# A value program's start regrouped, and a projection quarter of the first recurrence head in two halves

## The chip, the cores and the metric

One core of one Trainium2 chip runs the whole kernel. The metric is the time of one execution on the device in microseconds (us); a kernel's time is the median of its runs.

## What is computed

The reference is a decoder block on 1024 tokens of width 1024, all in float32. The parts that the change touches, cut to what matters:

```python
h = rmsnorm(x, mix_norm)                  # x * rsqrt(mean(x*x) + EPS) * gain
proj = h @ w_in                           # 1024 x 7168, split into hq, hf, hi, hg, rq, rk, rv, ...
# four recurrence heads of width 128, chunks of 64 tokens
qf = silu(hq); log_f = log(lb + (1 - lb) * sigmoid(hf)); k = 1 - exp(log_f)
o = scores(qf, k, decay) @ v + (qf * exp(b)) @ state
new_state = exp(b_last) * state + (k * exp(b_last - b)).T @ v
```

Four retention heads, gates, a mixture of 32 experts, a per-layer input embedding and a last norm follow.

## The kernel before

Every engine has its own instruction stream, written out by hand, and the streams meet only at semaphores (`wait_ge` and `then_inc`). A matrix product in float32 is made as three products of fp32r parts: each operand is split into a high part (a cast, ScalarE) and a low part (raw minus high, VectorE), and high x high, high x low and low x high are added up in PSUM.

**The value program** (`normalised_values`, line 227) runs first. It normalises x in 8 tiles of 128 tokens, turns each tile on TensorE into `turned` (eight transposes of 128x128, in two halves of four), splits the turned tile into `hT_hi` (`high`, line 319) and `hT_lo` (`low`, line 378), and multiplies with three blocks of 512 columns of `w_in` (`products`, lines 435 to 437). The weights of a block come in four quarters of two k-steps each (128x1024 elements), each cast by ScalarE (line 302) and subtracted by VectorE (line 359); `w_lo` lies where `w_raw` lay. Each k-step of `products` has three matmuls of 512 columns. For the first tile:

- SyncE issues the loads of x's first tile, the gain row, the identity, the first weight quarter, x's second tile, the other three quarters, and then the rest. The gain row and the identity count up one semaphore, `consts`.
- ScalarE: square with a sum (line 308), root (line 313), cast of weight quarter 0, the two halves of the turned tile, quarters 1 to 3, then square and root of tile 1.
- VectorE waits for both constants, then mean (line 364), reciprocal (line 367), the two scaling halves (line 371), low part of quarter 0, low parts of the two turned halves, low parts of quarters 1 to 3, then tile 1's scaling.
- TensorE waits for both constants, then transposes (line 420), then the products of tile 0; they wait for the low part of each turned half and each weight quarter.

**The recurrence heads** (`hgrn_heads`, line 470) follow after a barrier. A head is two projections of 128 rows by 1024 tokens (`piece`: a quarter of one is a half of the tokens by four of the eight k-steps, 12 matmuls of 512 columns, lines 718 to 720), seven levels of pair products (`pair`, line 741) with masks and scalings on VectorE between them, the turning of the keys (`keys`, line 750), their copy to SBUF (ScalarE, line 592), the state updates (`updates`, line 763), the chain of 15 states on VectorE (`states`, line 666), and the outputs (`output`, lines 780 and 784). The pieces of the next head's projections are put between the steps of this one. Heads 1 to 3 have one piece between keys and updates and one between updates and output. Head 0 starts one piece early (`early = 1`), so its last piece, the last quarter of head 1's q projection, comes between keys and updates, and nothing stands between updates and output:

```python
keys(i, 1)
next_piece(early + 6)
updates(i, 0)
updates(i, 1)
next_piece(early + 7)
output(i, 0)
```

`output(i, 0)` waits for 8 states, `output(i, 1)` for 15. The end of a projection block counts up `projected`, for which ScalarE's `gates_q` (line 566) and the cast into the freed weight slot (line 219) wait.

Later programs (retention, gates, merge, experts, end) are the same in both kernels. Between the first part and the second stands a barrier at which the semaphores of the first are cleared.

## Time and profile before

| | us |
|---|---|
| median of 3 runs | 1443.58 |
| lowest and highest of them | 1440.26, 1446.2 |
| the profiled execution's own time | 1441.37 |
| its span, first to last instruction | 1439.5 |
| TensorE (PE) busy in the span | 1390.9 (97%) |
| VectorE, ScalarE busy | 898.5 (62%), 646.2 (45%) |

The profile gives the instructions of one execution with start, length and, where an engine sat idle before one, the idle time and what released it. PE is TensorE, PEld its weight load, DVE VectorE, ACT ScalarE, SPq SyncE's DMA queue. A matmul of 512 columns is listed with a length that overlaps the next one; the distance from start to start is what it costs.

### The profile page before, as it was taken

The numbers are of one execution on the slowest core, as the hardware profiler recorded it, in microseconds if no ns is written. First come the engines' busy times: TensorE is split into PE (matmuls) and PEld (weight loads), VectorE is DVE, ScalarE is ACT, GpSimd is POOL, SyncE is SP. The second block draws the span as 40 slices with busy tenths as digits, with TensorE's granted clock in tenths as the row PEclk, the third lists the DMA queues.
The fourth block names the chain that finished last, engine by engine and source line by source line (L and its number), as shares of the span: only waits on it lengthen the run. The fifth ranks groups of instructions, "written<-read, shape, count | busy, mean of one in ns | idle before, by whom it ended". The sixth has DMA issues, their size and how long they took to land. (4 is left out here: it accounts for less than half of the span.)

```text
span 1439.5 us, 19074 instructions
## 1 busy us (share of the span) xinstructions
PE 1390.9 (97%) x7705; PEld 1160.5 (81%) x7705; DVE 898.5 (62%) x1188; ACT 646.2 (45%) x833; POOL 76.0 (5%) x71
## 2 busy tenths in 40 slices
PE   7999999999999999999999999996999999999998
PEld 5888778887888788878878889985788888877886
DVE  5510266658887476655563443347699999989574
ACT  5410222213333333333351112245588888888664
POOL 0000000000000000000000000002122212211000
PEclk9999999999999999999999999997899999999999
DMA  6200111015443621233344337314999999996231
GB/s 250 88 1 1 51 31 31 16 31 165 125 127 97 263 59 51 67 104 101 117 149 117 102 103 250 139 59 161 369 361 381 394 386 387 385 374 250 105 139 49
DMA packets 114089, 231.60 MB, mean 161 GB/s; under 512 B 13776, under 2 KB 73808, under 8 KB 99408
## 3 DMA queue, kind: packets, MB, share of 16 engines
q1 hardware_dynamic: 103456, 209.11, 41.1%
q0 software_dynamic: 9248, 16.80, 3.1%
q10 hardware_dynamic: 1296, 4.46, 0.8%
q8 instruction: 62, 1.02, 0.3%
q14 instruction: 27, 0.22, 0.0%
HBM read 200.97 MB, written 41.94 MB: 169 GB/s over the span
## 5 line engine op out<-in xcount | busy, mean ns | idle before, releaser
L1653 DVE TENSOR_TENSOR two_chunk_lo<-two_chunk_raw,two_hi 128x2048 fp32r<-128x2048 f32 x96 | 217.1, 2286 | 18.9 <-ACT two_hi L1649 18.9
L1649 ACT CAST two_hi<-two_chunk_raw 128x2048 fp32r<-128x2048 f32 x96 | 180.8, 1916 | 5.1 <-DMA two_chunk_raw<-w_e 4.6
L2876 PE MATMUL two_banks<-two_hi,two_xT_hi 128*128 128x512 f32 x256 | 104.3, 408 | 2.8 <-DVE two_xT_lo L2069 2.3
L2878 PE MATMUL two_banks<-two_hi,two_xT_lo 128*128 128x512 f32 x256 | 101.8, 398 | 0.0
L2877 PE MATMUL two_banks<-two_chunk_lo,two_xT_hi 128*128 128x512 f32 x256 | 101.7, 397 | 0.0
L1345 ACT CAST mix_w_hi<-mix_w_raw 128x512 fp32r<-128x512 f32 x72 | 44.7, 621 | 104.3 <-DVE mix_w_raw L1449 57.2
L1454 DVE TENSOR_TENSOR mix_w_lo<-mix_w_raw,mix_w_hi 128x512 fp32r<-128x512 f32 x72 | 49.6, 689 | 47.5 <-ACT mix_w_hi L1345 47.0
L435 PE MATMUL vals_sums<-vals_w_hi,mix_hT_hi 128*128 128x512 f32 x192 | 76.3, 397 | 2.1 <-DVE mix_hT_lo L378 2.1
L2742 PE MATMUL two_banks<-mix_y_hi,mix_w_hi 128*128 128x512 f32 x192 | 75.5, 393 | 2.1 <-PEq L146 2.1
L1566 PE MATMUL front_sums<-two_T_hi,mix_w_hi 128*128 128x512 f32 x192 | 75.3, 392 | 1.2 <-issue 1.2
L436 PE MATMUL vals_sums<-vals_w_lo,mix_hT_hi 128*128 128x512 f32 x192 | 75.5, 393 | 0.0
L437 PE MATMUL vals_sums<-vals_w_hi,mix_hT_lo 128*128 128x512 f32 x192 | 75.4, 392 | 0.0
L2743 PE MATMUL two_banks<-mix_y_lo,mix_w_hi 128*128 128x512 f32 x192 | 75.3, 392 | 0.0
L2744 PE MATMUL two_banks<-mix_y_hi,mix_w_lo 128*128 128x512 f32 x192 | 75.3, 392 | 0.0
L1568 PE MATMUL front_sums<-two_T_hi,mix_w_lo 128*128 128x512 f32 x192 | 74.9, 390 | 0.0
L1567 PE MATMUL front_sums<-two_T_lo,mix_w_hi 128*128 128x512 f32 x192 | 74.7, 389 | 0.0
L718 PE MATMUL front_sums<-mix_hT_hi,mix_w_hi 128*128 128x512 f32 x160 | 65.6, 410 | 1.1 <-PEq L156 1.1
L176 PE MATMUL front_sums<-mix_hT_hi,mix_w_hi 128*128 128x512 f32 x160 | 65.1, 407 | 1.4 <-DVE reten_state L985 1.4
L2758 PE MATMUL two_banks<-two_wo_hi,two_m_hi 128*128 128x256 f32 (+1 forms) x192 | 63.3, 329 | 0.0
L178 PE MATMUL front_sums<-mix_hT_hi,mix_w_lo 128*128 128x512 f32 x160 | 62.8, 393 | 0.0
L177 PE MATMUL front_sums<-mix_hT_lo,mix_w_hi 128*128 128x512 f32 x160 | 62.8, 392 | 0.0
L720 PE MATMUL front_sums<-mix_hT_hi,mix_w_lo 128*128 128x512 f32 x160 | 62.6, 391 | 0.0
(353 smaller groups left out, 3347.0 us busy)
## 6 DMA issues: line engine op xcount, KB each, us to landing
two_chunk_raw<-w_e SPq DMA_DIRECT2D x102, 1024.0 KB
mix_w_raw<-w_in SPq DMA_DIRECT2D x44, 512.0 KB, 3.9
quarter_sums<-two_T_buf_lo SPq DMA_DIRECT2D x32, 256.0 KB, 2.4
sigs<-two_staged SPq DMA_DIRECT2D x8, 1024.0 KB, 5.0
two_sig<-sigs SPq DMA_DIRECT2D x16, 512.0 KB, 4.5
two_r<-results SPq DMA_DIRECT2D x16, 512.0 KB, 4.9
vals_w_raw<-w_in SPq DMA_DIRECT2D x12, 512.0 KB, 8.7
heads_values<-x SPq DMA_DIRECT2D x8, 512.0 KB, 11.0
```

The source lines that it names most:

```text
L435: nc.tensor.matmul(sums[:, g % 4, :], sh, wh, start=(k == 0), stop=False)
L436: nc.tensor.matmul(sums[:, g % 4, :], sh, wl, start=False, stop=False)
L437: mm = nc.tensor.matmul(sums[:, g % 4, :], sl, wh, start=False, stop=(k == KT - 1))
L1566: nc.tensor.matmul(bank(i), wh[:, k], mh[:, k], start=(i < 4 and k == 0), stop=False, skip_group_check=True)
L1649: self.nc.scalar.copy(self.high(n)[:], self.raw(n)[:]).then_inc(self.hi_ok, 1)
L1653: self.nc.vector.tensor_tensor(self.low(n)[:], self.raw(n)[:], self.high(n)[:].bitcast(F32), ALU.subtract).then_inc(self.lo_ok, 1)
L2742: nc.tensor.matmul(sums, hi[:, k], yh, start=(k == 0), stop=False)
L2743: nc.tensor.matmul(sums, hi[:, k], yl, start=False, stop=False)
L2744: mm = nc.tensor.matmul(sums, lo[:, k], yh, start=False, stop=(k == kt - 1))
L2876: nc.tensor.matmul(sums, xT_hi[u][:, k, :], hi[:, cols], start=(k == 0), stop=False)
L2877: nc.tensor.matmul(sums, xT_hi[u][:, k, :], lo[:, cols], start=False, stop=False)
L2878: mm = nc.tensor.matmul(sums, xT_lo[u][:, k, :], hi[:, cols], start=False, stop=(k == last))
```

## The change

Four edits in the value program and one in head 0. ScalarE runs a square root on a one-element-wide tile, set to 1 by VectorE, before the first square. The semaphore of the constants is parted: the identity is waited for by TensorE alone, the gain row by VectorE ahead of the first scaling. Weight quarter 0 is split into its k-steps, each with a cast and a subtraction of its own; on ScalarE and VectorE the first turned half goes ahead of them and the second turned half behind them; TensorE waits for k-step 0 and k-step 1 apart. In head 0 the last piece is run as two halves of six matmuls, one where the piece was, one between updates and output. Four semaphores more are in use.

```diff
@@ -243,7 +243,9 @@
         sums = m.ps("sums", [P, 4, W])
         x_in = [m.sem(f"x_in{t}") for t in range(TT)]
         w_in = [m.sem(f"w_in{n}") for n in range(QUARTERS)]
-        consts = m.sem("consts")
+        gain_in, ident_in, warmed = m.sem("gain_in"), m.sem("ident_in"), m.sem("warmed")
+        warm = m.sb("warm", [P, 1])
+        step_hi_ok, step_lo_ok = m.sem("step_hi_ok"), m.sem("step_lo_ok")
         summed, mean_ok, rooted, rstd_ok = m.sem("summed"), m.sem("mean_ok"), m.sem("rooted"), m.sem("rstd_ok")
         scaled, turned_ok, hT_hi_ok, hT_lo_ok = m.sem("scaled"), m.sem("turned_ok"), m.sem("hT_hi_ok"), m.sem("hT_lo_ok")
         w_hi_ok, w_lo_ok, full = m.sem("w_hi_ok"), m.sem("w_lo_ok"), m.sem("full")
@@ -276,8 +278,8 @@
                 sp.dma_start(w_raw[:, b % 2, quarter(n), :], src).then_inc(w_in[n], 16)
 
             load_x(0)
-            sp.dma_start(gain_row[:], dram["mix_norm_row"].to_broadcast([P, D])).then_inc(consts, 16)
-            sp.dma_start(ident[:], dram["ident"]).then_inc(consts, 16)
+            sp.dma_start(gain_row[:], dram["mix_norm_row"].to_broadcast([P, D])).then_inc(gain_in, 16)
+            sp.dma_start(ident[:], dram["ident"]).then_inc(ident_in, 16)
             load_w(0, 0)
             load_x(1)
             for n in range(1, QUARTERS):
@@ -301,6 +303,13 @@
                     act.wait_ge(full, TT)
                 nc.scalar.copy(w_hi[:, b % 2, quarter(n), :], w_raw[:, b % 2, quarter(n), :]).then_inc(w_hi_ok, 1)
 
+            def first_step():
+                act.wait_ge(w_in[0], 16)
+                nc.scalar.copy(w_hi[:, 0, 0, :], w_raw[:, 0, 0, :]).then_inc(step_hi_ok, 1)
+
+            def second_step():
+                nc.scalar.copy(w_hi[:, 0, 1, :], w_raw[:, 0, 1, :]).then_inc(w_hi_ok, 1)
+
             def square(t):
                 act.wait_ge(x_in[t], 16)
                 if t:
@@ -312,8 +321,8 @@
                 act.wait_ge(mean_ok, t + 1)
                 nc.scalar.activation(stat[:, 2, t:t + 1], stat[:, 1, t:t + 1], ACT.Sqrt).then_inc(rooted, 1)
 
-            def high(t):
-                for half in range(2):
+            def high(t, halves=(0, 1)):
+                for half in halves:
                     act.wait_ge(turned_ok, 2 * t + half + 1)
                     ks = slice(4 * half, 4 * half + 4)
                     nc.scalar.copy(hT_hi[:, ks, t * P:(t + 1) * P], turned[:, t % 2, ks, :]).then_inc(hT_hi_ok, 1)
@@ -323,10 +332,14 @@
                 col = b * W
                 nc.scalar.copy(values[:, t, col:col + W], sums[:, group(b, t) % 4, :]).then_inc(stored[0], 1)
 
+            act.wait_ge(warmed, 1)
+            nc.scalar.activation(warm[:], warm[:], ACT.Sqrt).then_inc(warmed, 1)
             square(0)
             root(0)
-            weights(0, 0)
-            high(0)
+            high(0, (0,))
+            first_step()
+            second_step()
+            high(0, (1,))
             for n in range(1, QUARTERS):
                 weights(0, n)
             square(1)
@@ -366,13 +379,25 @@
                 dve.wait_ge(rooted, t + 1)
                 nc.vector.reciprocal(stat[:, 3, t:t + 1], stat[:, 2, t:t + 1]).then_inc(rstd_ok, 1)
                 dve.wait_ge(rstd_ok, t + 1)
+                if t == 0:
+                    dve.wait_ge(gain_in, 16)
                 for half in range(2):
                     cols = slice(half * HALF, (half + 1) * HALF)
                     nc.vector.scalar_tensor_tensor(out=x(t)[:, cols], in0=x(t)[:, cols], scalar=stat[:, 3, t:t + 1],
                                                    in1=gain_row[:, cols], op0=ALU.mult, op1=ALU.mult).then_inc(scaled, 1)
 
-            def low(t):
-                for half in range(2):
+            def first_step():
+                dve.wait_ge(step_hi_ok, 1)
+                nc.vector.tensor_tensor(w_lo[:, 0, 0, :], w_raw[:, 0, 0, :], w_hi[:, 0, 0, :].bitcast(F32),
+                                        ALU.subtract).then_inc(step_lo_ok, 1)
+
+            def second_step():
+                dve.wait_ge(w_hi_ok, 1)
+                nc.vector.tensor_tensor(w_lo[:, 0, 1, :], w_raw[:, 0, 1, :], w_hi[:, 0, 1, :].bitcast(F32),
+                                        ALU.subtract).then_inc(w_lo_ok, 1)
+
+            def low(t, halves=(0, 1)):
+                for half in halves:
                     dve.wait_ge(hT_hi_ok, 2 * t + half + 1)
                     ks = slice(4 * half, 4 * half + 4)
                     nc.vector.tensor_tensor(hT_lo[:, ks, t * P:(t + 1) * P], turned[:, t % 2, ks, :],
@@ -383,10 +408,12 @@
                 col = b * W
                 nc.vector.tensor_copy(values[:, t, col:col + W], sums[:, group(b, t) % 4, :]).then_inc(stored[1], 1)
 
-            dve.wait_ge(consts, 32)
+            nc.vector.memset(warm[:], 1.0).then_inc(warmed, 1)
             scale(0)
-            weights(0, 0)
-            low(0)
+            low(0, (0,))
+            first_step()
+            second_step()
+            low(0, (1,))
             for n in range(1, QUARTERS):
                 weights(0, n)
             scale(1)
@@ -428,7 +455,11 @@
                         turn(halfway)
                     if k % 4 == 0 and b == 0:
                         pe.wait_ge(hT_lo_ok, 2 * t + k // 4 + 1)
-                    if k % KQ == 0 and t == 0:
+                    if g == 0 and k == 0:
+                        pe.wait_ge(step_lo_ok, 1)
+                    elif g == 0 and k == 1:
+                        pe.wait_ge(w_lo_ok, 1)
+                    elif k % KQ == 0 and t == 0:
                         pe.wait_ge(w_lo_ok, 4 * b + k // KQ + 1)
                     sh, sl = hT_hi[:, k, t * P:(t + 1) * P], hT_lo[:, k, t * P:(t + 1) * P]
                     wh, wl = w_hi[:, b % 2, k, :], w_lo[:, b % 2, k, :]
@@ -437,7 +468,7 @@
                     mm = nc.tensor.matmul(sums[:, g % 4, :], sl, wh, start=False, stop=(k == KT - 1))
                 mm.then_inc(full, 1)
 
-            pe.wait_ge(consts, 32)
+            pe.wait_ge(ident_in, 16)
             turn(0)
             products(0, 0)
             turn(1)
@@ -699,10 +730,11 @@
 
         @block.tensor
         def _(pe):
-            def piece(i, u, n):
+            def piece(i, u, n, steps=(0, 1, 2, 3)):
+
 
                 half, part = PIECES[n]
-                if n == 0:
+                if n == 0 and steps[0] == 0:
                     pe.wait_ge(ring.lo_ok, 2 * i + u + 1)
                     if i and u == 0:
                         pe.wait_ge(sig, 3 * i - 1)
@@ -712,13 +744,13 @@
                         pe.wait_ge(out_stored, 2 * (i - 1))
                 cols = slice(half * HALF, (half + 1) * HALF)
                 out = sums[:, 1 - u, half, :]
-                for k in range(4 * part, 4 * part + 4):
+                for k in [4 * part + step for step in steps]:
                     wh, wl = ring.hi[:, u, k, :], ring.lo[:, u, k, :]
                     hh, hl = kept["hT_hi"][:, k, cols], kept["hT_lo"][:, k, cols]
                     nc.tensor.matmul(out, wh, hh, start=(k == 0), stop=False)
                     nc.tensor.matmul(out, wh, hl, start=False, stop=False)
                     mm = nc.tensor.matmul(out, wl, hh, start=False, stop=(k == KT - 1))
-                if n == len(PIECES) - 1:
+                if n == len(PIECES) - 1 and steps[-1] == 3:
                     mm.then_inc(projected, 1)
 
             def chunk(t, c):
@@ -804,10 +836,16 @@
                     next_piece(early + n - 1)
                 keys(i, 0)
                 keys(i, 1)
-                next_piece(early + 6)
+                if early:
+                    piece(1, 1, 3, (0, 1))
+                else:
+                    next_piece(6)
                 updates(i, 0)
                 updates(i, 1)
-                next_piece(early + 7)
+                if early:
+                    piece(1, 1, 3, (2, 3))
+                else:
+                    next_piece(7)
                 output(i, 0)
                 output(i, 1)
 
```

## Rows read from the trace of the kernel before

**Rows 1.** The page, first part: busy us, share of the span, instructions

```profile
PE 1390.9 (97%) x7705; PEld 1160.5 (81%) x7705; DVE 898.5 (62%) x1188; ACT 646.2 (45%) x833; POOL 76.0 (5%) x71
```

**Rows 2.** Waits of PE: us in total, times, longest

```profile
PE front_sums L780 <- DVE hgrn_state L666: 2.9, 2, 2.3
...
PE two_banks L2742 <- PEq L146: 2.1, 1, 2.1
```

**Rows 3.** Timeline of the start: start us, us, engine, line, operation

```profile
0.72 1.28 ACT L308 ACT_TABLE_LOAD   x1 [0.72 <-PEq L3150]
...
5.88 1.28 ACT L313 ACT_TABLE_LOAD   x1
6.66 0.15 DVE L364 TENSOR_SCALAR vals_stat<-vals_stat 128x1 f32<-128x1 f32 x1 [6.66 <-DMA kept_ident<-ident]
...
7.62 1.41 DVE L371 SCALAR_TENSOR_TENSOR heads_values<-heads_values,vals_stat,vals_gain_row 128x512 f32<-128x512 f32 x2
...
8.51 1.94 PE L420 MATMUL front_sums<-kept_ident,heads_values 128*128 128x128 f32 x8 [8.51 <-DVE heads_values L371]
8.67 1.04 ACT L302 CAST vals_w_hi<-vals_w_raw 128x1024 fp32r<-128x1024 f32 x1 [1.29 <-DMA vals_w_raw<-w_in]
9.64 0.59 ACT L319 CAST mix_hT_hi<-front_sums 128x512 fp32r<-128x512 f32 x1
...
10.90 1.28 DVE L378 TENSOR_TENSOR mix_hT_lo<-front_sums,mix_hT_hi 128x512 fp32r<-128x512 f32 x2
11.35 1.05 ACT L302 CAST vals_w_hi<-vals_w_raw 128x1024 fp32r<-128x1024 f32 x1 [0.27 <-DMA vals_w_raw<-w_in]
...
11.63 0.79 PE L435 MATMUL vals_sums<-vals_w_hi,mix_hT_hi 128*128 128x512 f32 x1 [1.18 <-DVE mix_hT_lo L378]
```

**Rows 4.** DMA issues of the first 20 us: KB each, us to landing

```profile
vals_gain_row<-mix_norm_row SPq DMA_DIRECT2D x1, 512.0 KB, 4.4
```

**Rows 5.** Timeline, the third tile's mean and scaling on DVE

```profile
21.74 0.15 DVE L364 TENSOR_SCALAR vals_stat<-vals_stat 128x1 f32<-128x1 f32 x1 [0.24 <-ACT mix_w_raw L308]
...
22.36 1.42 DVE L371 SCALAR_TENSOR_TENSOR heads_values<-heads_values,vals_stat,vals_gain_row 128x512 f32<-128x512 f32 x2
```

**Rows 6.** The page, fifth part: half-sized casts and subtractions (mean ns behind the bar)

```profile
L1345 ACT CAST mix_w_hi<-mix_w_raw 128x512 fp32r<-128x512 f32 x72 | 44.7, 621 | 104.3 <-DVE mix_w_raw L1449 57.2
L1454 DVE TENSOR_TENSOR mix_w_lo<-mix_w_raw,mix_w_hi 128x512 fp32r<-128x512 f32 x72 | 49.6, 689 | 47.5 <-ACT mix_w_hi L1345 47.0
```

**Rows 7.** Timeline of PE in the first tile's products

```profile
14.36 0.63 PE L435 MATMUL vals_sums<-vals_w_hi,mix_hT_hi 128*128 128x512 f32 x1
...
15.50 0.40 PE L435 MATMUL vals_sums<-vals_w_hi,mix_hT_hi 128*128 128x512 f32 x1
...
18.95 1.03 PE L420 MATMUL front_sums<-kept_ident,heads_values 128*128 128x128 f32 x8
```

**Rows 8.** Windows: length, busy us of PE, PEld, DVE, ACT, POOL, granted clock, DMA

```profile
11.60:15.20 3.60, 3.57 (x8) 2.81 (x9) 3.10 (x4) 3.00 (x4) 0.00 (x0) 1.00 1.05 409
742.40:745.85 3.45, 3.45 (x10) 2.67 (x9) 3.31 (x3) 3.45 (x5) 0.00 (x0) 0.51 0.91 286
```

**Rows 9.** Timeline of head 0, from its keys to its outputs

```profile
203.23 1.07 ACT L592 COPY hgrn_k_tok<-hgrn_turned 128x512 f32<-128x512 f32 x2 [7.49 <-PE hgrn_turned L750]
...
203.83 1.22 DVE L223 TENSOR_TENSOR mix_w_lo<-mix_w_raw,mix_w_hi 128x1024 fp32r<-128x1024 f32 x1
...
206.29 1.16 PE L763 MATMUL hgrn_pairs<-heads_values,hgrn_k_tok 64*128 64x128 f32 x16
206.40 1.02 ACT L566 ACTIVATE hgrn_sig_q<-front_sums 128x1024 f32<-128x1024 f32 x1 [2.10 <-PE front_sums L720]
...
207.50 3.03 DVE L666 SCALAR_TENSOR_TENSOR hgrn_state<-hgrn_state,hgrn_totals,hgrn_pairs 128x128 f32<-128x128 f32 x8 [2.46 <-PE hgrn_pairs L763]
...
210.68 1.09 PE L780 MATMUL front_sums<-hgrn_state,hgrn_q_scaled 128*64 128x128 f32 x16 [2.34 <-DVE hgrn_state L666]
...
213.34 1.09 PE L780 MATMUL front_sums<-hgrn_state,hgrn_q_scaled 128*64 128x128 f32 x16 [0.54 <-DVE hgrn_state L666]
```

## The prediction

> **What bounds the kernel now.** I read the page first: TensorE is busy for 97% of the span [rows 1], so a part of the change is worth what it takes out of TensorE's idle or low-clock time, and nothing else. The list of waits of TensorE then shows where it idles. The two places that the change touches are the start (first matmul only at 8.51 us [rows 3]) and head 0's outputs, behind the chain of states: 2.9 us in two waits, the longest 2.3 [rows 2]. Between the two, no wait of TensorE is listed from the first tile's end to the barrier in front of the heads. The timeline gives both places step by step; for the clock I compare distances between matmuls with the granted clock of the windows.
>
> **The start, edit by edit.** The chain is: square, mean, root, reciprocal, scaling, transposes, cast, low part, first product. Two things lie in it that the change takes out. A second table load of 1.28 us stands behind the square at 5.88, and the mean starts at 6.66, released by the identity's landing [rows 3]. With a square root first, its table comes at 0.72 in place of the first one, over by 2.0; x lands only at about 4.7, so load and warm-up are covered by 2.7 us, and nothing waits for the warm-up but the square behind it. That this table also serves squares and casts is seen in the third tile: from its mean at 21.74 to its scaling at 22.36 are 0.62 us, with no load between [rows 5]. So tile 0's mean can start at 5.9 and the scaling at 5.9 + 0.62 = 6.5 where it starts at 7.62: 1.1 us earlier. The gain row is issued ahead of the identity on the same queue and takes 4.4 us to land [rows 4]; the identity is there at 6.65. Were the gain row no sooner there than that, the scaling would wait 0.1 us for it; I take nothing. The identity is needed at 7.4, with 0.7 in hand.
>
> Transposes: 8.51 - 1.1 = 7.4; the first four take half of 1.94, done by 8.5. The casts are regrouped because weight quarter 0 lands late (cast at 8.67 after a wait for the DMA [rows 3]). Half-sized casts cost 0.62 and half-sized subtractions 0.69 [rows 6]; a turned half costs 0.59 on ScalarE and 1.28 / 2 = 0.64 on VectorE [rows 3]. ScalarE: first turned half 8.5 to 9.1, k-step 0 to 9.7, k-step 1 to 10.3, second half to 10.9, and then free before quarter 1 lands (11.35). VectorE: low half 9.1 to 9.8, k-step 0 (9.7) to 10.5, k-step 1 to 11.2, second low half to 11.8. TensorE can start at 10.6 instead of 11.63: **1.0 us earlier**. The split costs 0.2 us more on ScalarE (2 x 0.62 against 1.04) and about as much on VectorE; both lie in time in which these engines would wait for quarter 1. Queues: SyncE's next load waits for the first cast's count, which comes at 10.3 instead of 9.7. What stands behind it are weights of the second block, not needed for tens of us: zero.
>
> Two k-steps are 6 matmuls, 2.7 us at the rate seen (11.63 to 14.36 [rows 3, 7]). From 10.6 they would end at 13.2 or 13.3, but k-step 2 needs quarter 1: cast from 11.35 to 12.4 on a transfer that does not move, subtraction 1.22 more, so 13.7. This is what is late next, and it takes back 0.4: k-step 2 comes at 13.7 instead of 14.36, **0.66 us earlier**.
>
> What that is worth depends on the clock. Up to 14.36 the matmuls stand 0.43 to 0.45 us apart, and from 15.50 to 18.95 there are 15 in 3.45 us, 0.23 each [rows 7]: 512 columns at the low level (1.2 GHz) and then at the high one (2.4 GHz). The window 11.60:15.20 has a granted clock of 1.00 all the same, while the window 742.40:745.85, where the same distances stand, has 0.51 [rows 8]; at the start I go by the distances. If the rise stays at 15.3, the lead of 0.66 is 1.5 matmuls, worth 1.5 x 0.23 = 0.35. If it comes earlier by the 1.0 us by which the products start earlier, 1.4 matmuls are done by 14.3 and the other 16.6 take 3.8: the group ends at 18.1 for 18.95, 0.85 earlier. I take the middle, **0.6**: both ends are this near, and no row says which. Then tile 1 must be turned. Its scaling follows quarter 3's subtraction on VectorE, which ends at about 12.4 + 3 x 1.3 = 16.3, so the scaled halves come at 17.6 and 18.3 whatever TensorE does; transposes from 18.1 or 18.4 on find them. From there the cast and low part follow TensorE, and the lead is kept.
>
> The Trainium skill ("TensorE: Matmul & The Clock Gate", Part 1, the HAM clock gate) says that the clock gate runs by a free-running counter, which does not start with the kernel. By it the rise is not tied to the first matmul; the part would be worth 0.35 in an execution with the same phase, and any other amount in others.
>
> **Head 0.** Today the piece ends with its 12th matmul at about 206.2, the updates start at 206.29, and the chain of states starts at 207.50, when VectorE has been free since 203.83 + 1.22 = 205.05 [rows 9]. The first eight states end at 210.6 and release the first output at 210.68, after 2.34 us idle; the second output waits 0.54 more, until 213.34. With six of the matmuls moved behind the updates, these start 6 x 0.23 = **1.36 us earlier**, at 204.93. Their inputs are there: the two copies of the keys run from 203.23 to 204.3, 0.6 before that. VectorE takes up the states at 207.50 - 1.36 = 206.14, 1.1 us after it is free. The outputs come at 209.32 and 211.98; the six moved matmuls fill 1.4 of the 2.34 us, 0.9 us stay. So the whole 1.36 is gained: state chain and outputs move, and no matmul is added. What the change delays is the block's end: `projected` comes at about 208.4 instead of 206.2. Behind it ScalarE makes the sigmoid of q (1.02, from 206.40 to 208.5) and the cast of a weight block (1.04), to 210.5; the first output's store stands behind them and comes at 211.4, so 0.9 in hand. VectorE needs the sigmoid only behind the last state, at 211.8, with 2.4 in hand. If that cover were gone, head 1 would wait for q; it is not. A load of weights on SyncE's queue is tied to subtractions that do not move: zero.
>
> **Barrier.** Four more semaphores are cleared at the barrier where TensorE idles 2.1 us [rows 2]. These two programs alone have some 47 of them, so at one after the other 4 cost at most 4 x 2.1 / 47 = 0.2; at all at once, nothing. I take 0.
>
> **Sum.** 0.6 + 1.36 = 2.0 us; ends 0.35 + 1.36 - 0.2 = 1.5 and 0.85 + 1.36 = 2.2. The profiled execution took 1441.37 (span 1439.5), so its twin would take 1439.4 (span 1437.5). The median of the runs shown is 1443.58, 2.2 above it, and the runs lie between 1440.26 and 1446.2; on the median the forecast is 1443.58 - 2.0 = **1441.6**. What a measurement of this kernel can tell from no change is 0.5%, 7.2 us: neither the gain nor any rival reaches it.
>
> **Rivals.** (1) *The rise stays where it is*, or is free of the kernel: 0.35 + 1.36, 1441.9. For it: the low clock of rows 8 came in the middle of dense work, 0.8 us after it began behind the barrier. (2) *Low stretches come and go elsewhere.* The one at 742.40 lasted 3.45 us and cost 3.45 x (1 - 0.23 / 0.43) = 1.6 us [rows 8]; head 0's idle 2.34 us has none though it is as long as the barrier's. If a shift of 2 us undoes the one at the barrier, 1441.6 - 1.6 = 1440.0; if it brings one more, 1443.2. (3) *Head 0 gives nothing*: something else than the states, a late q or copy, holds its outputs. Then 1443.0. The margins of 0.6 to 2.4 speak against it. (4) *Slower: the first products run at the low clock to their end.* They start earlier, but with a new gap of 0.4 us ahead of k-step 2 (13.3 to 13.7), so that the rise comes late. Then k-steps 2 to 7 take 18 x 0.43 = 7.7, to 21.4 instead of 18.95: 2.4 lost against 1.36 gained, 1444.6. It is slower from the point where the rise comes later than about 19: then the group ends at 20.3 and the 1.36 are eaten. Against it: today's gap of 1.18 us in front of the products did not keep the clock from rising at 15.3. (5) *The change does not do what it says*: squares get a table of their own after all, the load stays at 5.88, and the root behind it keeps the scaling at 7.62. From transposes at 8.51 the regrouped casts start the products at 11.6, as now; only head 0's 1.36 is left: 1442.2.
>
> **How the numbers follow.** Forecast 0.50, (1) 0.18, (2) 0.18, (3) 0.04, (4) 0.07, (5) 0.03. They lie between 1440.0 and 1444.6, and the measured median has a scatter of its own: runs of one kernel differ by 5.9 us, so medians of three by some 2 to each side. Around the forecast the range is 1438.0 to 1445.0, and with about one in ten beyond each end it holds all cases but (4)'s upper half. All cases are within 7.2 us of 1443.58; beyond it lies only the scatter: 0.02 faster, 0.02 slower, 0.96 the same.
>
> **What the changed profile would show.** One table load before the square, none at 5.88; the mean at 5.9, scaling at 6.5, transposes at 7.4; the first product at 10.6; k-step 2 at 13.7 behind a wait of 0.4 for the low part of quarter 1; tile 1's transposes between 18.1 and 18.6. In head 0 two groups of six matmuls around the updates, the wait before the first output about 0.95 instead of 2.34, the second still 0.54, and heads 1 to 3 unchanged. From the first output on everything 1.9 to 2.2 us earlier. It is wrong if a table load stays behind the square, if the matmuls stay 0.43 apart beyond 16 us, if the wait at the first output doesn't shrink by 1.36, or if a new low stretch appears later.

## The result and the profile after

The changed kernel takes 1437.32 us in the median of 12 runs (1435.12 to 1439.07), the kernel before 1441.16 us in 12 runs of its own (1438.11 to 1446.2). The ratio is 0.9974 with an interval from 0.9964 to 0.9984: 3.8 us less, between 2.3 and 5.2. The forecast was 2.0 us less and 1441.6, with a range from 1438.0. The time lies below the range, the gain is nearly twice the forecast. It is 0.26% of the time. The profiled execution took 1435.12, its span is 1433.3.

The start, from the timeline of the changed kernel (start us, length us, engine, line, operation, and the idle time with its releaser):

```profile
0.72 1.28 ACT L336 ACT_TABLE_LOAD   x1 [0.72 <-PEq L3188]
...
5.95 0.15 DVE L377 TENSOR_SCALAR vals_stat<-vals_stat 128x1 f32<-128x1 f32 x1 [5.09 <-ACT mix_w_raw L317]
...
6.58 1.42 DVE L386 SCALAR_TENSOR_TENSOR heads_values<-heads_values,vals_stat,vals_gain_row 128x512 f32<-128x512 f32 x2
...
7.48 1.94 PE L447 MATMUL front_sums<-kept_ident,heads_values 128*128 128x128 f32 x8 [7.48 <-DVE heads_values L386]
...
10.66 0.77 PE L466 MATMUL vals_sums<-vals_w_hi,mix_hT_hi 128*128 128x512 f32 x1 [1.24 <-DVE vals_w_lo L391]
...
13.44 0.79 PE L466 MATMUL vals_sums<-vals_w_hi,mix_hT_hi 128*128 128x512 f32 x1
...
18.28 1.03 PE L447 MATMUL front_sums<-kept_ident,heads_values 128*128 128x128 f32 x8
```

Against [rows 3, 7]: one table load, the scaling 1.04 us earlier, the first product 0.97, k-step 2 0.92 (quarter 1 landed 0.27 sooner in this execution), tile 1's transposes 0.67.

Head 0 in the same view:

```profile
204.29 1.16 PE L795 MATMUL hgrn_pairs<-heads_values,hgrn_k_tok 64*128 64x128 f32 x16
...
205.50 3.03 DVE L697 SCALAR_TENSOR_TENSOR hgrn_state<-hgrn_state,hgrn_totals,hgrn_pairs 128x128 f32<-128x128 f32 x8 [1.10 <-PE hgrn_pairs L795]
206.27 0.50 PE L750 MATMUL front_sums<-mix_hT_hi,mix_w_hi 128*128 128x512 f32 x1
...
208.68 1.09 PE L812 MATMUL front_sums<-hgrn_state,hgrn_q_scaled 128*64 128x128 f32 x16 [0.75 <-DVE hgrn_state L697]
...
211.34 1.09 PE L812 MATMUL front_sums<-hgrn_state,hgrn_q_scaled 128*64 128x128 f32 x16 [0.54 <-DVE hgrn_state L697]
```

The wait before the first output is 0.75 where it was 2.34, the second still 0.54 [rows 9]. The outputs come 2.00 us earlier: 0.65 from the start and 1.35 from here. So in this pair of executions both parts did in the timeline what was forecast. Yet the two spans differ by 6.2. Marks that both kernels have, behind head 0:

| mark on TensorE | before | changed | earlier by |
|---|---|---|---|
| first output of head 0 | 210.68 | 208.68 | 2.00 |
| first transposes of the gates | 472.31 | 470.33 | 1.98 |
| first product behind the barrier | 741.63 | 737.11 | 4.52 |
| transposes behind the gathered rows | 1003.30 | 998.82 | 4.48 |
| product behind its wait for an expert's low part | 1036.36 | 1028.93 | 7.43 |

The jumps lie where the change touches nothing. The windows show what lies in two of them (window, length, busy us of PE, PEld, DVE, ACT, POOL, granted clock, DMA share, GB/s). In the kernel before:

```profile
474.00:476.00 2.00, 2.00 (x6) 1.52 (x6) 2.00 (x4) 0.35 (x1) 0.00 (x0) 0.50 1.14 329
1019.00:1022.00 3.00, 3.00 (x8) 2.30 (x7) 3.00 (x3) 1.24 (x1) 0.00 (x0) 0.50 0.94 387
```

and at the same steps of the changed kernel:

```profile
472.00:474.00 2.00, 2.00 (x10) 1.65 (x9) 2.00 (x4) 0.37 (x1) 0.00 (x0) 1.00 1.13 328
1013.00:1016.00 3.00, 3.00 (x15) 2.48 (x14) 3.00 (x3) 1.44 (x1) 0.00 (x0) 1.00 1.00 414
```

At 0.50 TensorE does 6 matmuls in 2 us, at 1.00 it does 10. The second stretch is what one execution happened to have, not what the change took away: the third profile of the changed kernel, below, had it again.

```profile
1013.20:1016.20 3.00, 3.00 (x8) 2.33 (x8) 3.00 (x3) 1.55 (x1) 0.00 (x0) 0.50 1.02 423
```

The first stretch never came back. It lies behind TensorE's wait for the gates' first scaled tile, which is as long in both kernels:

```profile
472.31 1.63 PE L1549 MATMUL gate_turned<-kept_ident,heads_values 128*128 128x128 f32 x8 [2.21 <-DVE heads_values L1418]
```

All five traces of kernels with head 0 as before and no matmuls added (before, before again, the start alone and the two parts of the start by themselves, all below) have low clock right behind it; none of the six with head 0 regrouped and none added (three of changed, two of head 0 alone, one with the whole quarter behind) has. The start alone, then the third profile of the changed kernel:

```profile
473.00:475.00 2.00, 2.00 (x8) 1.71 (x7) 2.00 (x3) 0.85 (x2) 0.00 (x0) 0.50 1.11 317
```

```profile
473.00:475.00 2.00, 2.00 (x11) 1.63 (x10) 2.00 (x4) 0.54 (x2) 0.00 (x0) 1.00 1.14 326
```

One pair of profiles can't tell the two stretches apart, nor where the 3.8 us of the medians come from. The experiments had to.

### The profile page after: what moved, and what is told of

It is laid out like the page before. It is cut to its first block and busy times, and to the rows that moved or that the text cites. A ratio compares the mean times of both kernels' runs of the same rounds, so it can differ in the third digit from the quotient of the medians.

```text
span 1433.3 us, 19077 instructions
## 1 busy us (share of the span) xinstructions
PE 1386.7 (97%) x7705; PEld 1156.6 (81%) x7705; DVE 898.5 (63%) x1190; ACT 645.1 (45%) x834; POOL 76.9 (5%) x71
```

## The experiments

Eighteen kernels ran, in groups, each group on one chip and against the same runs of the kernel before. Four theories: (1) only the waits seen to shrink count, the rest is chance; (2) TensorE's clock falls after head 0's wait in a part of the executions; (3) the start is worth more in most executions than in the profiled one; (4) it matters when later steps come.

**The start alone, head 0 alone, the whole quarter behind the updates, and the change again.**

```diff
-                if early:
-                    piece(1, 1, 3, (0, 1))
-                else:
+                if not early:
                     next_piece(6)
                 updates(i, 0)
                 updates(i, 1)
-                if early:
-                    piece(1, 1, 3, (2, 3))
-                else:
-                    next_piece(7)
+                next_piece(7)
```

(the third kernel, against the changed one; the first two take one function from each kernel)

> The value program as changed, the recurrence heads as before. Theory 1 (only the waits that are seen to shrink count): the first product at 10.7 us, tile 1's transposes 0.67 us earlier, everything later by the same, head 0's idle of 2.34 us unchanged; 0.65 us less than before in the median. Theory 2 (the clock at head 0 is where the rest comes from): the same 0.65. Theory 3 (the start is worth more in most executions than in the profiled one, because the clock rises at another time): 1.5 to 2.5 us less.

> The value program as before, head 0's last quarter in two halves. Theory 1: outputs of head 0 1.36 us earlier, the wait before them about 0.95 instead of 2.34, 1.36 us less in the median. Theory 2 (in a part of the executions of the kernel before, the idle 2.34 us bring the clock down, which costs 1.6 us each time): 2 to 3 us less in the median, and a scatter of the runs about half of that of before. Theory 3: 1.36.

> The changed kernel with all 12 matmuls of the quarter behind the updates. The updates need the keys' copies and the states need VectorE, which is busy with a weight subtraction until 204.4; states at 204.45 instead of 205.50, so the second output comes 1.0 to 1.1 us earlier than in the changed kernel, at about 210.3, and the first right behind the piece at 208.0. All theories: 1.0 us less than the changed kernel, with the wait in front of the first output gone.

> The changed kernel again, as the measure for the three others on the same chip. Theory 1: 2.0 us less than before. Theories 2 and 3: 3 to 4.5 us less, as in the first 12 runs (3.8). If it is chance which later stretches have the low clock, the profile shows other places with it than the first one.

Measured, as ratio to before with its interval: start alone 0.9987 (0.9978 to 0.9996), 1.9 us less; head alone 0.9975 (0.9963 to 0.9986), 3.6 less; whole quarter behind 0.9960 (0.9945 to 0.9975), 5.8 less; the change again 0.9973 (0.9961 to 0.9984), 3.9 less. The start allows theory 1, since its interval holds 0.65 (it begins at 0.6), but 1.9 is also what theory 3 asked for (1.5 to 2.5). The head's part does not fit theory 1: its interval begins at 2.0, the wait that it takes away is 1.36.

The kernel with the whole quarter behind is the fastest up to here. Its timeline:

```profile
202.89 1.22 DVE L223 TENSOR_TENSOR mix_w_lo<-mix_w_raw,mix_w_hi 128x1024 fp32r<-128x1024 f32 x1
202.93 1.16 PE L795 MATMUL hgrn_pairs<-heads_values,hgrn_k_tok 64*128 64x128 f32 x16 [0.24 <-ACT hgrn_k_tok L623]
...
204.14 3.03 DVE L697 SCALAR_TENSOR_TENSOR hgrn_state<-hgrn_state,hgrn_totals,hgrn_pairs 128x128 f32<-128x128 f32 x8
...
207.85 1.09 PE L812 MATMUL front_sums<-hgrn_state,hgrn_q_scaled 128*64 128x128 f32 x16
...
209.97 1.09 PE L812 MATMUL front_sums<-hgrn_state,hgrn_q_scaled 128*64 128x128 f32 x16
```

Updates now wait 0.24 for the keys' copy, states begin when VectorE is free of its weight subtraction, and both waits before the outputs are gone: keys at 201.66, second output 8.31 later, against 9.39 in the changed kernel (keys at 201.95). That is the 1.1 expected in the timeline. In the medians it is 1.9 less than the change beside it, with intervals that overlap.

**Filling head 0's wait without moving anything.** Nine matmuls that nobody needs, before the output's wait for the states:

```diff
+                    if i == 0:
+                        for n in range(9):
+                            nc.tensor.matmul(sums[:, 1, 0, :], kept["hT_lo"][:, 4, 0:P], kept["hT_hi"][:, 4, 0:HALF],
+                                             start=True, stop=True)
                     pe.wait_ge(state_ok, SU * i + 8)
```

> The kernel before with 9 matmuls that nobody needs (2.0 us) in head 0's wait of 2.34 us, written to a bank that the first output overwrites; no step is earlier or later, only TensorE's idle time there is 0.3 us instead of 2.34. Theory 1 (only seen waits count, the rest of the gain is chance): no difference from before. Theory 2 (the idle time brings the clock down after it in a part of the executions): 0.5 to 2 us less than before; 2.4 less if this is the whole excess of the head's part over 1.36.

The second kernel has the two halves of the change, and six such matmuls between the first half and the updates:

> Head 0's quarter in two halves as in the change, the value program as before, and six matmuls that nobody needs ahead of the updates, so that updates, states and outputs come when they came in the kernel before; the wait before the first output is about 0.95 us. Theory 1: no difference from before. Theory 2: 0.5 to 2.4 us less than before, as in the kernel with the wait filled. If the excess comes from where later steps stand in time, both kernels show nothing and the head's part alone keeps its 3.6.

Filled: 0.9997 (0.9988 to 1.0005), 0.4 us less. Halves late: 0.9990 (0.9981 to 0.9999), 1.4 less. The clock after this wait is not the whole excess, 2.4 lies outside the first interval; a part of it is left open by both.

**TensorE busy from the start.** To see what the low clock of the first products costs, 24 small matmuls on zeros run before the first transposes, then 15:

```diff
+            pe.wait_ge(still_ok, 1)
+            for n in range(24):
+                nc.tensor.matmul(sums[0:64, 3, 0:P], still[:, 0:64], still[:], start=True, stop=True)
             pe.wait_ge(ident_in, 16)
```

> The changed kernel with 24 small matmuls on zeros on TensorE from 1 us on, which end before its first transposes at 7.5 (the added work is not needed). If they bring the clock up, the transposes take half the time, the first product starts at 10.1 instead of 10.66 at 0.23 us per matmul, waits for the weight quarters, and tile 1's transposes start at 17.5 instead of 18.3: 0.7 to 0.9 us less than the changed kernel. If work on zeros or its amount does not count: no difference.

> The same with the whole quarter of head 0 behind the updates: 0.7 to 0.9 us less than the kernel with the whole quarter behind (0.9960 of before), so about 1434.4; 0.9955 of before. All theories agree on it; it is the candidate for the fastest.

> The kernel with the busy start and the whole quarter behind, with 15 small matmuls for 24: these took 0.167 us each in two rows at the busy start and would end at 6.1 to 6.5, ahead of the transposes at 7.5. First product at 10.1 and at the high clock, waits for quarters 1 to 3, tile 1's transposes at 17.5: 0.7 us less than the kernel with the whole quarter behind. With the work ended too early the clock may be low again at 10: then no difference.

They gave 0.9986 (0.9976 to 0.9996), 0.9962 (0.9949 to 0.9975) and 0.9965 (0.9952 to 0.9978), none faster than its base. The 24 held TensorE until 9.04, and only then came the transposes. In the profile each small matmul has two entries. The 15 ended at 6.6 and did what they should, to no avail:

```profile
1.08 5.48 PE L474 MATMUL vals_sums<-vals_still 128*64 128x128 f32 x30 [1.08 <-DVE vals_still L412]
...
10.32 0.47 PE L467 MATMUL vals_sums<-vals_w_hi,mix_hT_hi 128*128 128x512 f32 x1 [1.49 <-DVE vals_w_lo L391]
...
11.56 0.40 PE L469 MATMUL vals_sums<-vals_w_hi,mix_hT_lo 128*128 128x512 f32 x1
13.67 0.50 PE L467 MATMUL vals_sums<-vals_w_hi,mix_hT_hi 128*128 128x512 f32 x1 [1.72 <-DVE vals_w_lo L372]
...
17.96 1.03 PE L448 MATMUL front_sums<-kept_ident,heads_values 128*128 128x128 f32 x8
```

Six products at 0.23 us each are over at 11.8, and then TensorE waits 1.72 us for quarter 1. Tile 1's transposes come at 17.96, 0.3 before the changed kernel's, not 0.8. With the clock up, the weights set the pace. So even with the clock high from the first product on, tile 1 comes 1.0 us before [rows 7], less than theory 3's 1.5.

**The same work later.** Nine matmuls that nobody needs behind head 0's outputs in the kernel before, six in the changed one:

```diff
                 output(i, 1)
+                if i == 0:
+                    for n in range(9):
+                        nc.tensor.matmul(turned[0][:].rearrange("p a b -> p (a b)"), kept["hT_lo"][:, 4, 0:P],
+                                         kept["hT_hi"][:, 4, 0:HALF], start=True, stop=True)
```

> The kernel before with 9 matmuls that nobody needs behind head 0's outputs: everything from head 1 on comes 2.0 us later. Theory 1 (later stretches of low clock come by chance, whatever the kernel): 2.0 to 2.1 us more than before. Theory 4 (which later places get the low clock hangs on when they come, so that a shift by some us is worth more or less than itself): off from 2.0 by 1.5 us or more, either way.

> The changed kernel with 6 such matmuls behind head 0's outputs: from head 1 on it stands 1.4 us later, where the kernel with the start alone stands. Theory 1: 1.4 us more than the changed kernel, so 0.6 us less than before. Theory 2 (a part of the excess comes from the clock at head 0's wait, which is still filled here): 1.1 to 1.6 us less than before. Theory 4: as before_later, off from the sum by 1.5 us or more.

> The changed kernel a third time, on the same chip as the two delayed ones. Theory 1: the mean over the repeats goes towards 2.0 us less than before; the first two gave 3.8 and 3.9 by their ratios. Theory 4: 3.5 to 4.5 less again.

Before later: 1.0008 (0.9999 to 1.0018), 1.2 us more for 2.0 added. Changed, later: 0.9991 (0.9982 to 1.0000). Changed, third time: 0.9969 (0.9956 to 0.9982), 4.5 less than before. The shift by 1.4 us cost 3.2 here and the shift by 2.0 cost 1.2 there. The deviations, 1.8 and -0.9, have opposite signs. Only the first passes the 1.5 us that theory 4 asked for. The profile of the delayed changed kernel has the stretch behind the gates' wait again. In the kernel with the late halves, whose gates' transposes start at 472.80 against 472.81 here, it is missing. Changed and delayed, then late halves:

```profile
475.00:477.00 2.00, 2.00 (x6) 1.52 (x6) 2.00 (x3) 0.00 (x0) 0.00 (x0) 0.50 1.26 332
```

```profile
475.00:477.00 2.00, 2.00 (x11) 1.65 (x10) 2.00 (x3) 0.00 (x0) 0.00 (x0) 1.00 1.18 317
```

So a delay can bring the stretch back, as theory 4 has it, but the time since the kernel's start alone does not decide.

**Three waits for one, and the measurement itself.** In heads 1 and 2 the late piece goes ahead of the updates too, so that each head has head 0's wait; the second kernel fills all three:

```diff
                 next_piece(early + 6)
+                if i in (1, 2):
+                    next_piece(7)
                 updates(i, 0)
                 updates(i, 1)
-                next_piece(early + 7)
+                if i == 3:
+                    next_piece(7)
```

> The kernel before, with the same wait of 2.34 us in heads 1 and 2 as in head 0 (both late pieces ahead of the updates). Seen waits alone: 2 x 2.72 = 5.4 us more than before. Theory 2 (the clock falls after such a wait in a part of the executions): 6.4 to 8.6 more.

> The same order of work, with 9 matmuls that nobody needs in each of the three waits. Theory 1: the same time as with the three waits. Theory 2: three times what filling one wait gives, so 1.5 to 4.8 us less than with the three waits.

> The kernel before, run as a kernel of its own beside the runs of before that every call has. It shows how far two equal kernels lie apart in this measurement: no difference, within 1 us, if the repeats can be trusted; 1 us or more less if the runs of before carry something of their own, which would take that much from every excess.

> Head 0's part alone a second time. Seen waits alone: 1.36 less than before. Theory 2: 1.9 to 3. The first time it was 3.6 by the ratio, with an interval from 2.0 to 5.3; a second value near 1.4 to 2 puts the excess down to chance, one near 3.6 says that it is real.

Three waits: 1.0042 (1.0029 to 1.0055), 6.1 us more. Filled: 1.0020 (1.0011 to 1.0029), 2.9 more. Theory 2 asked for 6.4 to 8.6 with three waits; 6.1 lies under it, and the interval (4.2 to 7.9) also holds the 5.4 of the seen waits. Filling the three waits gives **3.2 us back**, though no step comes earlier. That is what theory 2 asked for (1.5 to 4.8), but it can't be shared out as 1.1 for each wait: in the two profiles the stretch behind the gates' wait, which nobody filled, is gone as well. Three waits, then filled:

```profile
480.00:482.00 2.00, 2.00 (x7) 1.52 (x6) 2.00 (x4) 0.20 (x1) 0.00 (x0) 0.50 1.14 324
```

```profile
480.00:482.00 2.00, 2.00 (x10) 1.67 (x9) 2.00 (x4) 0.20 (x1) 0.00 (x0) 1.00 1.15 326
```

That a low clock can follow a wait such as head 0's, the traces do show. In the repeated kernel before, the wait is the same 2.34 us as in [rows 9], but what comes behind it differs:

```profile
210.88 1.98 PE L780 MATMUL front_sums<-hgrn_state,hgrn_q_scaled 128*64 128x128 f32 x16 [2.34 <-DVE hgrn_state L666]
212.78 1.67 PE L784 MATMUL front_sums<-heads_values,hgrn_scores 64*64 64x128 f32 x16
214.39 1.09 PE L780 MATMUL front_sums<-hgrn_state,hgrn_q_scaled 128*64 128x128 f32 x16
```

```profile
211.00:214.00 3.00, 3.00 (x28) 2.67 (x30) 2.79 (x8) 0.00 (x0) 0.00 (x0) 0.50 0.03 5
```

The first output takes 1.98 us for 1.09 and the second starts at 214.39, 3.51 after the first, not 2.66. In the kernel with three waits the third had it:

```profile
251.00:254.00 3.00, 2.46 (x43) 2.04 (x40) 2.79 (x8) 0.58 (x1) 0.00 (x0) 1.00 0.00 0
292.00:295.00 3.00, 3.00 (x32) 2.50 (x30) 2.86 (x6) 0.06 (x1) 0.00 (x0) 0.58 0.02 5
```

All traces together have nine such waits of 2.34 us (one each in before, before again, before later, start alone and the two parts of the start below, three here), and three were followed by a clock of 0.50: in before again, in before later, and the third one here. Set against the first profile of before, the way from head 0's updates to the retention's first wait was longer for it by 0.8, 1.2 and 0.9 us, with the work added in those kernels taken off. None of the thirteen traces with a wait of 0.75 us or less at this place shows it, those of the changed kernel among them. Three in nine at some 1 us each is an estimate of 0.3 us per wait, close to the 0.4 that filling head 0's wait gave.

The repeated kernel before gave 0.9989 (0.9977 to 1.0000): two equal kernels lay 1.6 us apart, more than the 1 us expected. Head 0's part a second time: 0.9970 (0.9959 to 0.9982), 4.3 less.

**The two parts of the start, one execution each.**

```diff
-            high(0, (0,))
-            first_step()
-            second_step()
-            high(0, (1,))
+            weights(0, 0)
+            high(0)
```

(ScalarE's side of the first kernel, VectorE's and TensorE's alike; the second keeps the steps and drops the early square root and the parted constants)

> The value program with the root's table first and the constants counted apart, but weight quarter 0 in one piece and in the old order; head 0 as before. Transposes at 7.5 as in the change. ScalarE then waits for quarter 0 (lands at 8.6) and casts it to 9.7, the first turned half to 10.2; VectorE subtracts quarter 0 to 10.95 and makes the first low half to 11.5: first product at 11.6, where it is before. The 1.0 us earlier at the transposes is lost again: 0 gained.

> The value program with quarter 0 in k-steps and the new order, but the root's table behind the square and both constants waited for first; head 0 as before. Transposes at 8.5 as before. First turned half cast at 9.6, k-step 0 at 10.1 to 10.7, its low part 10.9 to 11.5: first product at 11.55, at most 0.1 us earlier. The second turned half is cast until 11.7, so quarter 1 is cast 0.3 us later than before and k-step 2 may come later: 0 gained, or 0.3 lost.

With the table and the constants alone the transposes come at 7.45 and the first product at 11.20:

```profile
8.24 1.05 ACT L304 CAST vals_w_hi<-vals_w_raw 128x1024 fp32r<-128x1024 f32 x1 [1.92 <-DMA vals_w_raw<-w_in]
...
11.20 0.80 PE L458 MATMUL vals_sums<-vals_w_hi,mix_hT_hi 128*128 128x512 f32 x1 [1.81 <-DVE mix_hT_lo L401]
```

Quarter 0 landed 0.43 us sooner than in [rows 3]. From its cast to the first product are 2.96 us here and 2.96 there: nothing gained by the edit, ScalarE now waits 1.92 for the quarter. With the steps alone:

```profile
8.28 1.94 PE L443 MATMUL front_sums<-kept_ident,heads_values 128*128 128x128 f32 x8 [8.28 <-DVE heads_values L381]
...
11.46 0.76 PE L462 MATMUL vals_sums<-vals_w_hi,mix_hT_hi 128*128 128x512 f32 x1 [1.24 <-DVE vals_w_lo L386]
```

From the transposes to the first product are 3.18 us, against 3.12 before and 3.18 with both. Nothing gained either. Each part alone is hidden by the other's chain; together they give 1.0 us at the first product. The whole executions took 1438.64 and 1438.47 us beside one of the kernel before with 1442.33; one execution each is too little to price the parts.

**The low clock of whole executions.** For every execution the mean granted clock is known. One less that clock, times the span, is the time lost to the low clock if TensorE is busy all the while (a stretch that falls into a wait costs less, and the low clock of the first products is not in it [rows 8]). In each group it was 16.9 to 17.3 us for the kernel before, and in the three sets of the changed kernel 15.1, 15.0 and 14.9. All in us, against the kernel before of the same group; minus is less. The first column is the change of the waits in the timeline and of the work added (the start with the 0.65 of the first pair), the second the change of the time lost to the clock:

| kernel | waits and work | clock | sum | measured |
|---|---|---|---|---|
| changed, second set | -2.0 | -2.0 | -4.0 | -3.9 |
| changed, third set | -2.0 | -2.1 | -4.1 | -4.5 |
| head 0 alone | -1.4 | -2.7 | -4.1 | -3.6 |
| head 0 alone again | -1.4 | -2.9 | -4.3 | -4.3 |
| start alone | -0.65 | -0.6 | -1.2 | -1.9 |
| whole quarter behind | -3.1 | -2.6 | -5.7 | -5.8 |
| before again | 0 | -1.1 | -1.1 | -1.6 |
| wait filled | 0 | -1.1 | -1.1 | -0.4 |
| halves late | 0 | -1.8 | -1.8 | -1.4 |
| before, later | +2.0 | -0.6 | +1.4 | +1.2 |
| changed, later | -0.6 | -1.6 | -2.2 | -1.3 |
| three waits | +5.4 | +2.1 | +7.5 | +6.1 |
| three filled | +5.4 | -2.5 | +2.9 | +2.9 |
| busy start, 24 | -2.0 | -0.9 | -2.9 | -2.0 |
| 24, whole behind | -3.1 | -1.1 | -4.2 | -5.5 |
| 15, whole behind | -3.1 | -2.2 | -5.3 | -5.0 |

The standard error of the clock column is 0.5 to 1.2 us. All sums lie within the measured intervals, and the sums of the changed kernel are near the measured gain where the waits alone give half of it. So the excess goes with less time at the low clock. Not all of the column need be time gained: among the executions of one kernel, 1 us more of it went with 0.4 us more time.

## Why the prediction was wrong

**The start** came out as worked out in the first pair of profiles: transposes 7.48 for 7.4, first product 10.66 for 10.6, then a wait for quarter 1, and 0.67 at tile 1 for the 0.6 taken. The wait for quarter 1 was 0.1 instead of 0.4, because the quarter landed sooner. That pair was a good draw. Tile 1's transposes came at 18.9 in the mean of the nine traces with the old start (18.44 to 19.80) and at 18.7 in the six with the whole new one (17.99 to 19.33): x lands and the clock rises at another time in each. What the start is worth in the mean is open between nothing and the forecast. The text also overlooked that TensorE waits 0.96 us before the second tile's products; the changed kernel has the same wait.

**Head 0** came out in the timeline: 1.35 for 1.36 us. The wait before the first output was 0.75 for 0.95, since the six moved matmuls cost more than 6 x 0.23 where TensorE goes over from one kind of matmul to the other. The covers held: the sigmoid of q ended at 209.0, VectorE needed it at 211.2.

**The first step that failed is the base.** The range was laid around 1443.58, the median of three runs. The profiled execution had 1441.37, and twelve runs of the kernel before gave 1441.16. Of the 4.3 us between forecast and measured time 2.4 are this. The same sum from 1441.16 is 1439.2, and a range as wide around it would have held 1437.32. The scatter of medians was stated as 2 to each side, and the base alone used it up.

**The second step that failed is the clock behind TensorE's waits, put at nothing in the sum.** The sum took only waits and the first products' clock; the profiled execution's twin was to have the same low stretches everywhere else. The text noted that head 0's wait of 2.34 us has no low clock behind it "though it is as long as the barrier's", and took that one execution for all: three in nine such waits had it. Filling the wait alone gave 0.4 us (from 1.7 less to 0.7 more), so this place is a small part. A larger one lies behind the gates' wait of 2.21 us. From the gates' first transposes to the first product behind the barrier the twelve traces with that stretch took 268.7 us in the mean (267.9 to 269.6), the eight without it 266.9 (266.4 to 267.8): 1.8 us. With the 1.8 the sum is 3.8, and the three sets of the changed kernel gave 3.8, 3.9 and 4.5. Rival (2) had this mechanism, a shift by 2 us that undoes a stretch elsewhere; it had the place wrong (the barrier's stretch is in the first profile of the changed kernel too, and missing in the other two) and only 0.18 of the chances.

**What stays open** is why the stretch behind the gates' wait goes. The wait is 2.21 us in all twenty traces, and no experiment filled or moved it alone. A delay brought it back in one kernel and not in another with the same arrival, so the place is shown by traces of one execution each, and the rule is not. A repeat of the kernel before also had 1.1 us less low clock than its group and was 1.6 faster: a part of any single set's excess can be chance, but all five sets with the change in head 0 deviate to the same side.

On the other rivals: the clock did not stay low through the first products in the changed kernel's profile; in the second run of it the rise came at 16.9, with the first product at 10.69, and tile 1's transposes came at 19.2: up to there that execution was no faster than the one of before in [rows 7]. In the first profile the rise came at 14.8:

```profile
14.46 0.56 PE L468 MATMUL vals_sums<-vals_w_hi,mix_hT_lo 128*128 128x512 f32 x1
```

```profile
16.50 0.56 PE L467 MATMUL vals_sums<-vals_w_lo,mix_hT_hi 128*128 128x512 f32 x1
```

The matmul of 0.56 is the one in which the distance changes from 0.43 to 0.23, in the first and in the second run of the changed kernel. The same program with the same start thus had the rise 2 us apart, once beyond the 16 us that the prediction had named as a sign of being wrong. The Trainium skill's rule ("TensorE: Matmul & The Clock Gate", Part 1), by which the counter behind the clock does not start with the kernel, agrees with these two rows.

## What to carry to other kernels

A wait of TensorE costs its length, and in a part of the executions a stretch of low clock behind it; one profile shows one draw. A change by 2 us can add or remove such a stretch behind a wait that it doesn't touch. So compare not only the spans: compare the mean granted clock of all executions, and look behind each wait of some 2 us in several profiles. Where two chains meet at one product, shortening either alone gives nothing: find the step where they join. And a forecast of a few us needs a base from more than three runs.

## What the runs showed of the hardware

A stretch of low clock can follow a wait of only 2.34 us, and did so three times in nine: behind the same wait, the second output started 2.66 or 3.51 us after the first. Behind a wait of 2.21 us it came in twelve of twenty traces, at some 1.8 us each. With TensorE kept busy ahead of them, the products stood 0.23 us apart from the second on (10.63 to 11.56), where without it they stood 0.43 apart up to 14.46 in one execution and up to 16.50 in another.
